# Ten value rows of an expert sum go from the first block's feed-forward network to GpSimd beside the first latent mixer

## The chip, the cores and the metric

One core of a Trainium2 chip. The time is the device time of one execution of the program in microseconds; the kernel before took 2988.73 us (median of three runs, 2986.16 to 2989.93). All data are 32-bit floats.

## The reference, cut to what matters

A first block (two layers of a hybrid mixer and a convolutional feed-forward network, "FFN") works on a stream `x` of 256 tokens. A second block (two layers) has a latent stream, which starts from the first block's result, and a context stream `h_ctx` of 256 tokens, which does not. The context stream ends its first layer with an expert layer (`peer`), and only its keys and values of the second layer are used afterwards.

```python
def peer(h, w_pq, sub_keys, u_tab, v_tab):
    ...            # each token: 8 heads x 16 picked experts = 128 rows of u_tab and v_tab
    def chunk(args):
        hc, ec, wc = args                                     # 128 tokens
        u = jnp.take(u_tab, ec, axis=0)
        act = jax.nn.gelu(jnp.einsum('cd,ced->ce', hc, u), approximate=False)
        v = jnp.take(v_tab, ec, axis=0)
        return jnp.einsum('ce,ced->cd', (act * wc).astype(h.dtype), v)

# second block, layer 0, context stream:
h_ctx = h_ctx + cg1 * merge_groups(oc_attn, oc_conv, ...)
h_ctx = h_ctx + cg2 * peer(modulate(h_ctx, csh2, cs2), ...)
# second block, layer 1, context stream: keys and values from modulate(h_ctx, ...)
```

What matters here is the last sum of `chunk` for the second 128 tokens of the context (the "second context tile"): 128 value rows a token, each of 1024 numbers, weighted and added up.

## The kernel before, in words

**Order of the work.** The context stream's first layer comes first, up to the picked expert numbers. Then come the first block's two layers, and its engines' gaps carry the context's expert layer "beside": layer 0 of the first block carries the first context tile, layer 1 the second. Then come the two layers of the latent stream. Every engine has its own program, written out by hand in order, and semaphores join them.

**Beside the first block.** One row of every token's list is 128 partitions by 1024 numbers, gathered by one indirect DMA that GpSimd issues (`first_pool`, L2524) into a ring of ten slots (eight of `ROWS`, two of `ACC`). VectorE (DVE) uses the rows in turn: 128 dot products (`dots`, L2316), then the value sums (`sums`, first L2326, then L2329, one instruction a row: total = row x coefficient + total, into `H[:, 0]`). GpSimd fetches row n when row n - 10 has been used.

**The FFN.** Eleven pairs of column groups. A pair is an up product on TensorE (PE, L2117), a depthwise convolution of three taps on DVE (L2472, L2474), a Gelu on ScalarE, a product on DVE (L2484) that frees the down product (L2127). In DVE's program `rows_beside` stands between a pair's taps and its L2484, so the down product of pair i waits for the rows put beside pair i. `SUMS` says how many rows each of the pairs 2 to 9 gets. The weights of a pair, two up loads and one down load of 1 MB, are loaded by SyncE's queue (SP) some two pairs ahead.

**Rows left over.** The last 26 (`LEFT`) of the second tile's 128 rows are not summed beside the FFN: 5 behind the first tile's norm, 3 in the head of the latent stream and 18 at the start of the first latent layer (`left_sums`, L1269). Their fetches (`left_fetch`, L416) reuse the `ROWS` slots.

**First latent mixer.** After the left fetches GpSimd builds 31 diagonal matrices for a convolution (`stream_pool`, L1208: 128 by 128 each, 16 of them in `CT` and, after the last of TensorE's input products, 15 in `XT`) and then waits for the first picks of the latent expert layer, whose rows it fetches in pairs (L2882). DVE runs the other three quarters of the 31-tap convolution (L1339, L1341, three instructions of 128 by 256 a tap) between the maxima of the attention heads (L1421), then norms, then the search for the picks. `rot_ready` is DVE's signal that queries and keys are rotated and that the cached context keys and values in `KV` have been copied.

**The sum's use.** SP stores `H[:, 0]` to DRAM, and late in the first latent layer's expert loop (row 200 of 256, `keys_dve` step 0, L2594) DVE takes it from there for the second layer's context keys. `FG` is a buffer for the final gain that is filled only at the end of the program.

Of the kernel before, what the change touches and what calls it, by code (L numbers as in the profile page):

```python
# [23 lines left out]
ALU = mybir.AluOpType  # L24
# [3 lines left out]
P = 128  # L28
D = 1024
# [65 lines left out]

LEFT = 26
LEFT_FIRST, LEFT_SECOND = 5, 8


FOUND = [(0, 0, 1), (0, 1, 2)] + [(t, 2 * q, 2 * q + 2) for t in range(TT) for q in range(4) if t + q]  # L100
# [94 lines left out]
def program(nc, A, out):  # L195
    with ExitStack() as ctx:
# [15 lines left out]
        raw_loaded = sem("raw_loaded")  # L212
        small_loaded = sem("small_loaded")
        gains_loaded = sem("gains_loaded")
        x_loaded = sem("x_loaded")
        cleared = sem("cleared")
        consts_loaded = sem("consts_loaded")
        mod_read = sem("mod_read")
# [6 lines left out]
        beside_used = sem("beside_used")  # L225
        ctx_loaded = sem("ctx_loaded")
        tables_loaded = sem("tables_loaded")
        final_loaded = sem("final_loaded")
        final_ready = sem("final_ready")
        out_stored = sem("out_stored")  # L230

# [171 lines left out]
            n += l * 2 * PICKS  # L403
            engine.wait_ge(row_landed[n % BESIDE], 16 * (n // BESIDE + 1))

        def left_slot(i):
            return i if i < RING else 2 + (i - RING) % (RING - 2)

        def left_in(engine, i):
            slot = left_slot(i)  # L410
            beside = (L * 2 * PICKS - LEFT - 1 - slot) // BESIDE + 1
            engine.wait_ge(row_landed[slot], 16 * (beside + (1 if i < RING else 2 + (i - RING) // (RING - 2))))

        def left_fetch(i):
            m = PICKS - LEFT + i
            nc.gpsimd.indirect_dma_start(  # L416
                ROWS[:, left_slot(i), :], None, one_by_one, bass.IndirectOffsetOnAxis(IDXV[L - 1][:, m:m + 1], 0),
            ).then_inc(row_landed[left_slot(i)], 16)

        def mod_half(g):  # L420
            s0 = {LOWER: 0, UPPER: 2}[MOD_HOME[g]]
# [772 lines left out]
        def stream_pool(pool, s, groups, B, left=False):  # L1194

            if left:
                for i in range(LEFT):
                    if i >= RING:
                        pool.wait_ge(left_used, i - RING + 3)
                    else:  # L1200
                        last = L * 2 * PICKS - LEFT - 1
                        pool.wait_ge(beside_used, last - (last - left_slot(i)) % BESIDE + 1)
                    left_fetch(i)
            pool.wait_ge(s.cols_ready, 1)
            for k in range(TAPS2):
                if k in (0, 16):
                    pool.wait_ge(s.groups_done, groups.of(*{0: ("xT", TT - 1, 1), 16: ("u", 7)}[k]))
                nc.gpsimd.tensor_scalar(diag(k), ident, B["COLC"][:, 3, k:k + 1], None, ALU.mult).then_inc(s.diag_ready, 1)  # L1208

        def norm_steps(dve, s, link):  # L1210
            cur = {"stat": 0}
# [52 lines left out]
        def left_sums(dve, i0, i1):  # L1264
            for i in range(i0, i1):
                m = PICKS - LEFT + i
                left_in(dve, i)
                dve.wait_ge(*((left_used, i) if i else (beside_used, L * 2 * PICKS - LEFT)))
                nc.vector.scalar_tensor_tensor(H[:, 0, :], ROWS[:, left_slot(i), :], COEF[:, 0, m:m + 1], H[:, 0, :], ALU.mult, ALU.add  # L1269
                                               ).then_inc(left_used, 1)  # L1270

# [385 lines left out]
        with ExitStack() as ph:  # L1657
# [150 lines left out]
            def context_sp(sp):  # L1808
# [35 lines left out]
                sp.wait_ge(s.groups_done, groups.of("pq", TT - 1, 1))  # L1844
                mod_load(sp, 8)
                mod_stored_to(sp, 5)
                sp.dma_start(X[:], x_dram).then_inc(x_loaded, 16)
                sp.wait_ge(s.groups_done, groups.of("ps", TT - 1, 1, 1))
                sp.wait_ge(layers[0].stored, 16)
                bias_sp(sp)  # L1850
# [70 lines left out]
        with ExitStack() as ph:  # L1921
# [45 lines left out]
            NPC = len(PROJ_CH)  # L1967
            EARLY, TURNED, PER_HEAD, LATE = 42, 6, 2, 24
            DOTS = [8, 12, 12]
            SUMS = [[15] * 8, [13] * 3 + [12] * 5]  # L1970
            BEHIND = 2

            PROJ_ORDER = [(c, t) for t in range(TT) for c in range(3)] + [(c, t) for c in range(3, NPC) for t in range(TT)]
# [3 lines left out]
            def first_pe(pe):  # L1977
                for l in range(L):
                    s, groups = layers[l], of_first[l]
                    banks = Banks(pe, [0, 1, 2, 3])  # L1980
                    if l == 0:
                        pe.wait_ge(cleared, 1)
                        pe.wait_ge(layers[1].act_out_ready, 1 + TT)
                        pe.wait_ge(layers[1].weights_spread, TT)
                        pe.wait_ge(x_loaded, 16)
                    else:
                        pe.wait_ge(cleared, 2)
                    pe.wait_ge(raw_loaded, 16 * 2 * (l + 1))
# [309 lines left out]
            def first_dve(dve):  # L2298
# [4 lines left out]
                for l in range(L):  # L2303
# [186 lines left out]
                    dve.wait_ge(s.rows_loaded, 32)  # L2490
                    for t in range(TT):
                        if t:
                            sums(PICKS - (LEFT if l else 0) - taken["sums"])
                            if l:
                                left_sums(dve, 0, LEFT_FIRST)
                        dve.wait_ge(s.groups_done, groups.of(*(("down_first",), ("down", PAIRS - 1))[t]))
                        norm(t, lambda n: PS[:, 4 + 2 * t + n, :], 3 + t, D)
                        if t == 0 and l + 1 < L:
                            dve.wait_ge(cleared, 2)
                            columns(l + 1)  # L2500
                        if l + 1 == L:
                            latent_dve_head(dve, t)

            def first_pool(pool):
                for l in range(L):
                    fetches = 2 * PICKS - (LEFT if l else 0)
                    for n in range(fetches):
                        if l == 0 and n == 2:
                            pool.wait_ge(raw_loaded, 16 * 2)
# [79 lines left out]
        def keys_dve(dve, s, link, groups, B, statistic, inverse, step):  # L2589
            k4 = KVS[:, :, 0:KVW].rearrange("p t (h d) -> p t h d", h=KVH)  # L2590
            if step == 0:
                dve.wait_ge(keys_loaded, 16 * 6)

                link(nc.vector.tensor_tensor(KS, KS, KGATE.rearrange("p (o d) -> p o d", o=1).to_broadcast([P, TT, D]), ALU.mult))  # L2594
                link(nc.vector.tensor_tensor(KX, KX, KS, ALU.add))
                for t in range(TT):
# [45 lines left out]
        with ExitStack() as ph:  # L2642
            B = stream_buffers(ph, True)
            SCALE = B["SCALE"]
            FG = sbuf("FG", [P, D], at=ph)
            of_layer = [Groups() for _ in range(L)]

            def latent_pe(pe):
# [49 lines left out]
            def latent_sp(sp):  # L2698
                for l in range(L):
                    s, groups = layers[l], of_layer[l]  # L2700

                    def before():
                        if l == 0:
                            sp.wait_ge(beside_used, L * 2 * PICKS - LEFT)
# [17 lines left out]
                sp.dma_start(FG[:], A["final_g_2"].rearrange("(o n) -> o n", o=1).to_broadcast([P, D])).then_inc(final_loaded, 16)  # L2722
# [72 lines left out]
            def latent_dve(dve):  # L2795
                def final(t):
                    r = norms[L - 1][1](8 + t, 1)
                    if t == 0:
                        dve.wait_ge(final_loaded, 16)
# [206 lines left out]
```

## Time and profile before

| | |
|---|---|
| three timed runs | 2986.16, 2988.73, 2989.93 us |
| profiled execution, first to last instruction (span) | 2956.6 us |
| median of the runs less the span | 32.1 us |
| busy: PE, DVE, GpSimd (POOL), ScalarE (ACT) | 83%, 71%, 38%, 28% of the span |
| DMA, mean over the span | 351 GB/s |
| mean granted TensorE clock | 0.910 |

The profile has no time of its own execution other than the span; what lies around the span is taken from the runs. "Idle before" in its rows is the engine's idle time ahead of an instruction, and the arrow names what ended it. L numbers are lines of the kernel before.

### The profile page before, as it was taken

What the parts mean: (1) busy time and instruction counts of PE and PEld (TensorE: products, weight loads), DVE (VectorE), ACT (ScalarE), POOL (GpSimd) and SP (SyncE); (2) the same over time, 40 slices, a digit from 0 to 9 for tenths busy, and PEclk for the clock granted to TensorE, in tenths of its full rate; (3) what the DMA queues carried; (4) which work ended last, traced back from release to release, by engine and by line L of the source; (5) the groups of instructions that cost most, each with busy time, mean ns of one, the idle gap of its engine ahead of it and who ended that gap; (6) DMA issues with size and microseconds to landing.
All of it is one profiled execution on the core that took longest, in us unless ns stands there. A gap on an engine that the chain in (4) does not pass through costs nothing.

```text
span 2956.6 us, 27829 instructions
## 1 busy us (share of the span) xinstructions
PE 2457.2 (83%) x8610; PEld 1390.2 (47%) x8610; DVE 2104.7 (71%) x4478; ACT 819.5 (28%) x2274; POOL 1124.3 (38%) x1121
## 2 busy tenths in 40 slices
PE   6995897987897989888799787778897897877776
PEld 4664464765556566565444333323374443333322
DVE  1659479788888978787777677754376776777654
ACT  1231111000012000023444333334324443443443
POOL 1100444766554666470233333333211333333332
PEclk9988887998996999999999899899998998999999
DMA  8348999999999999980799999999732998999998
GB/s 348 147 182 346 368 415 362 379 410 412 408 396 362 404 410 413 383 299 1 284 399 410 368 420 416 414 411 386 322 117 101 363 416 359 420 418 419 414 420 336
DMA packets 183478, 1038.89 MB, mean 351 GB/s; under 512 B 26971, under 2 KB 28978, under 8 KB 99876
## 3 DMA queue, kind: packets, MB, share of 16 engines
q0 software_dynamic: 147456, 805.37, 67.6%
q1 hardware_dynamic: 35292, 230.38, 19.5%
q8 instruction: 70, 1.15, 0.2%
q10 hardware_dynamic: 584, 1.36, 0.1%
q14 instruction: 76, 0.62, 0.1%
HBM read 1032.60 MB, written 4.44 MB: 351 GB/s over the span
## 4 chain that ended last, share of the span: by engine, by line
DMA 32%; PE 27%; DVE 26%; issue 7%; POOL 4%; ACT 4%; SPq 0%; ACTq 0%; DVEq 0%; POOLq 0%
DMA W<-in_peer_uv,IDX 14%; PE PS L2693 13%; PE PS L333 9%; DMA ROWS<-in_peer_uv,IDX 8%; DMA ROWS<-in_peer_uv,COEF 3%; DVE ROWS L1341 3%; DVE ROWS L2316 3%; POOL ROWS L2524 3%; DVE W L2829 2%; DMA ROWS<-in_peer_uv,IDXV 2%; DVE PROD L2329 1%; DMA G<-in_peer_uv,IDX 1%; PE PS L2127 1%; PE PS L469 1%; PE PS L2117 1%
## 5 line engine op out<-in xcount | busy, mean ns | idle before, releaser
L2693 PE MATMUL PS<-W,SCALE 128*128 128x512 f32 x1712 | 840.5, 638 | 219.6 <-ACT SCALE L2777 219.5
L2829 DVE CUSTOM_DVE_ANT_0 W<-W,PS 128x1024 f32<-128x1024 f32 x428 | 515.2, 1219 | 336.4 <-DMA W<-in_peer_uv,IDX 335.0
L2882 POOL DMA_INDIRECT W<-in_peer_uv,IDX x428 | 408.0, 953 | 684.6 <-PE PS L2693 667.0
L2693 PEld LDWEIGHTS PS<-W,SCALE 128*128 128x128 f32 x1712 | 332.0, 203 | 707.9 <-issue 706.4
L2524 POOL DMA_INDIRECT ROWS<-in_peer_uv,IDX x206 | 219.8, 1067 | 401.1 <-DVE IDX L1638 150.3
L2117 PE MATMUL PS<-XT,W 128*128 128x256 f32 x1408 | 307.2, 379 | 0.0
L2117 PEld LDWEIGHTS PS<-XT,W 128*128 128x128 f32 x1408 | 267.7, 190 | 45.5 <-issue 10.1
L2770 ACT ACTIVATE DOT<-DOT 128x1 f32<-128x1 f32 x512 | 103.6, 202 | 651.5 <-DVE DOT L2829 644.2
L333 PE MATMUL PS<-W,XT 128*128 128x512 f32 (+2 forms) x576 | 222.1, 548 | 10.8 <-ACT XT L948 5.7
L333 PE MATMUL PS<-XT,W 128*128 128x128 f32 (+1 forms) x1344 | 218.2, 323 | 3.7 <-ACT XT L1061 3.7
L2777 ACT ACTIVATE SCALE<-C,COEF 128x128 f32<-128x128 f32 x512 | 205.6, 402 | 49.4 <-PE PS L2693 2.7
L2316 DVE CUSTOM_DVE_ANT_0 ROWS<-ROWS,PS 128x1024 f32<-128x1024 f32 x154 | 183.0, 1218 | 48.8 <-DMA ROWS<-in_peer_uv,IDX 46.3
L333 PEld LDWEIGHTS PS<-XT,W 128*128 128x128 f32 x1344 | 200.7, 194 | 26.8 <-issue 6.7
L333 PEld LDWEIGHTS PS<-W,XT 128*128 128x128 f32 x576 | 109.7, 201 | 121.0 <-issue 109.6
L2773 ACT ACTIVATE COEF<-DOT,WGT 128x1 f32<-128x1 f32 x512 | 150.9, 295 | 48.3 <-ACT DOT L2770 0.8
L333 PE MATMUL PS<-W,CT 128*128 128x512 f32 x320 | 147.9, 619 | 6.9 <-ACT CT L1112 4.2
L2329 DVE SCALAR_TENSOR_TENSOR PROD<-ROWS,COEF,PROD 128x1024 f32<-128x1024 f32 x102 | 131.0, 1284 | 30.6 <-DMA ROWS<-in_peer_uv,COEF 21.2
L2524 POOL DMA_INDIRECT ROWS<-in_peer_uv,COEF x102 | 114.8, 1126 | 57.5 <-DVE PROD L2329 30.8
L2329 DVE SCALAR_TENSOR_TENSOR H<-ROWS,COEF,H 128x1024 f32<-128x1024 f32 x81 | 104.0, 1284 | 24.2 <-DMA ROWS<-in_peer_uv,IDXV 17.5
L1341 DVE SCALAR_TENSOR_TENSOR ROWS<-ROWS,COLC 128x256 f32<-128x256 f32 x270 | 115.5, 482 | 2.1
L2524 POOL DMA_INDIRECT ROWS<-in_peer_uv,IDXV x82 | 95.2, 1161 | 56.1 <-DVE H L2329 33.2
L2127 PE MATMUL PS<-W,PROJ 128*128 128x512 f32 x160 | 84.1, 686 | 33.6 <-DVE PROJ L2484 33.6
(407 smaller groups left out, 3127.4 us busy)
## 6 DMA issues: line engine op xcount, KB each, us to landing
W<-in_w_up SPq DMA_DIRECT2D x44, 1024.0 KB, 12.1
W<-in_w_in SPq DMA_DIRECT2D x21, 2048.0 KB, 11.1
W<-in_w_mod SPq DMA_DIRECT2D x7, 4096.0 KB, 12.7
W<-in_w_down SPq DMA_DIRECT2D x22, 1024.0 KB, 8.0
W<-in_peer_wq SPq DMA_DIRECT2D x6, 2048.0 KB, 9.1
W<-in_w_o SPq DMA_DIRECT2D x6, 2048.0 KB, 9.6
W<-in_w_out SPq DMA_DIRECT2D x4, 2048.0 KB, 11.7
W<-in_peer_uv,IDX POOLq DMA_INDIRECT x428, 12.7
```

The source lines that it names most:

```text
L333: ins = nc.tensor.matmul(PS[:, b, cols[0]:cols[1]], lhs(k), rhs(k), start=start and k == 0, stop=stop and k == n_k - 1)
L1341: ins = nc.vector.scalar_tensor_tensor(B["U"][:, j, :], B["PAD"][:, j, k:k + S], tap, B["U"][:, j, :], ALU.mult, ALU.add)
L2117: ins = nc.tensor.matmul(PS[:, 2 * r + half, j * S:(j + 1) * S], up_half(i, half)[:, k, j * P:(j + 1) * P], XT[:, k, :], start=(k == 0), s ...
L2127: ins = nc.tensor.matmul(PS[:, 4 + 2 * t + n, :], HG[r][:, j, t * P:(t + 1) * P], wslot(2 + r, 2, D)[:, j, n * 512:(n + 1) * 512], start=F ...
L2316: nc.vector.tensor_tensor_reduce(beside_slot(l, m), beside_slot(l, m), h, 1.0, 0.0, ALU.mult, ALU.add, DOT[:, 0, m:m + 1]).then_inc(beside ...
L2329: nc.vector.scalar_tensor_tensor(total, slot, coef, total, ALU.mult, ALU.add).then_inc(beside_used, 1)
L2524: nc.gpsimd.indirect_dma_start(beside_slot(l, n), None, one_by_one, bass.IndirectOffsetOnAxis(index[:, n % PICKS:n % PICKS + 1], 0),).then ...
L2693: ins = nc.tensor.matmul(PS[:, SUMS2[t] + h, :], SCALE[:, n % NSCALE, :], v_of(n)[:, h * 512:(h + 1) * 512], start=m == 0, stop=m == PICKS ...
L2773: nc.scalar.activation(COEF[:, t, one], DOT[:, t, one], ACT.Copy, scale=WGT[:, t, one]).then_inc(s.coef_ready, 1)
L2777: nc.scalar.activation(SCALE[:, n % NSCALE, :], ident, ACT.Copy, scale=COEF[:, t, one]).then_inc(s.scale_ready, 1)
L2829: nc.vector.tensor_tensor_reduce(u_of(n), u_of(n), h_of(t), 1.0, 0.0, ALU.mult, ALU.add, DOT[:, t, m:m + 1]).then_inc(s.rows_used, 1)
L2882: nc.gpsimd.indirect_dma_start(pair_slot(n), None, in_pairs, bass.IndirectOffsetOnAxis(IDX[:, t, m:m + 1], 0),).then_inc(pair_landed[fetch ...
```

## The change

Ten more rows of the second context tile (`POOLED`) leave `sums`: 92 instead of 102 rows are summed beside the FFN of the first block's layer 1, and the pairs get 12, then seven times 11 rows, where they had three times 13 and five times 12. GpSimd fetches and sums these ten itself, behind the 31 diagonals and ahead of the latent expert loop, in three slots (two in `KV`, one in `PROJ2`): for each row a multiply by the coefficient and, from the second on, an add to a total that is kept in `FG`. DVE adds that total in `keys_dve` step 0 with one new instruction. Two semaphores are renamed into others to make room, and the counts of landed rows follow.

```diff
+POOLED, POOLED_SLOTS = 10, 3
+BESIDE_ROWS = L * 2 * PICKS - LEFT - POOLED
...
+        def pooled_row(B, j):
+            return (KV[:, 0:D], KV[:, D:2 * D], B["PROJ2"][:, D:2 * D])[j % POOLED_SLOTS]
+
+        def pooled_fetch(B, j):
+            m = PICKS - LEFT - POOLED + j
+            nc.gpsimd.indirect_dma_start(
+                pooled_row(B, j), None, one_by_one, bass.IndirectOffsetOnAxis(IDXV[L - 1][:, m:m + 1], 0),
+            ).then_inc(row_landed[j % POOLED_SLOTS], 16)
+
+        def pooled_sums(pool, s, B):
+            total = B["FG"][:]
+            pool.wait_ge(s.rot_ready, 1)
+            for j in range(POOLED_SLOTS - 1):
+                pooled_fetch(B, j)
+            for j in range(POOLED):
+                if j:
+                    pool.wait_ge(pooled, j)
+                if j + POOLED_SLOTS - 1 < POOLED:
+                    pooled_fetch(B, j + POOLED_SLOTS - 1)
+                slot, m = j % POOLED_SLOTS, PICKS - LEFT - POOLED + j
+                pool.wait_ge(row_landed[slot], 16 * (ROWS_LANDED[slot] + j // POOLED_SLOTS + 1))
+                coef = COEF[:, 0, m:m + 1]
+                if j == 0:
+                    nc.gpsimd.tensor_scalar(total, pooled_row(B, j), coef, None, ALU.mult).then_inc(pooled, 1)
+                else:
+                    nc.gpsimd.tensor_scalar(pooled_row(B, j), pooled_row(B, j), coef, None, ALU.mult).then_inc(pool_scaled, 1)
+                    pool.wait_ge(pool_scaled, j)
+                    nc.gpsimd.tensor_tensor(total, pooled_row(B, j), total, ALU.add).then_inc(pooled, 1)
+            pool.wait_ge(pooled, POOLED)
...
             for k in range(TAPS2):
...
                 nc.gpsimd.tensor_scalar(diag(k), ident, B["COLC"][:, 3, k:k + 1], None, ALU.mult).then_inc(s.diag_ready, 1)
+            if left:
+                pooled_sums(pool, s, B)
...
-            SUMS = [[15] * 8, [13] * 3 + [12] * 5]
+            SUMS = [[15] * 8, [12] + [11] * 7]
...
-                            sums(PICKS - (LEFT if l else 0) - taken["sums"])
+                            sums(PICKS - (LEFT + POOLED if l else 0) - taken["sums"])
...
-                    fetches = 2 * PICKS - (LEFT if l else 0)
+                    fetches = 2 * PICKS - (LEFT + POOLED if l else 0)
...
                 dve.wait_ge(keys_loaded, 16 * 6)
-
+                dve.wait_ge(pooled, POOLED)
+                link(nc.vector.tensor_tensor(KS[:, L - 1, :], KS[:, L - 1, :], B["FG"][:], ALU.add))
```

## Rows read from the trace of the kernel before

**Rows 1.** The page's head: span; busy time, share and instructions by engine.
```profile
span 2956.6 us, 27829 instructions
PE 2457.2 (83%) x8610; PEld 1390.2 (47%) x8610; DVE 2104.7 (71%) x4478; ACT 819.5 (28%) x2274; POOL 1124.3 (38%) x1121
```

**Rows 2.** PE in time, FFN of layer 1: start, duration, instruction, idle before.
```profile
1050.27 7.11 PE L2127 MATMUL PS<-W,PROJ 128*128 128x512 f32 x16 [2.99 <-DVE PROJ L2484]
...
1191.53 8.80 PE L2127 MATMUL PS<-W,PROJ 128*128 128x512 f32 x16 [4.40 <-DVE PROJ L2484]
...
1213.98 7.03 PE L2127 MATMUL PS<-W,PP 128*128 128x512 f32 x16
...
1234.66 7.03 PE L2127 MATMUL PS<-W,PROJ 128*128 128x512 f32 x16
```

**Rows 3.** What PE waited for, 990 to 1260 us: total, times, longest.
```profile
PE PS L2127 <- DVE PROJ L2484: 9.9, 3, 4.4
PE PS L2127 <- DVE PP L2484: 7.7, 3, 4.0
```

**Rows 4.** Stretches: length, busy us (instructions) by engine, clock, DMA share, GB/s.
```profile
1166.00:1191.00 25.00, 21.13 (x82) 15.12 (x80) 18.09 (x20) 1.22 (x2) 13.41 (x12) 1.00 1.02 412
...
1330.00:1371.00 41.00, 35.94 (x187) 25.33 (x186) 40.06 (x91) 13.02 (x32) 0.00 (x0) 0.99 0.00 1
1371.00:1418.00 47.00, 38.95 (x164) 24.29 (x162) 28.05 (x69) 22.12 (x47) 0.03 (x1) 0.90 0.00 1
```

**Rows 5.** DMA from 1050 to 1191 us: bytes; issues, KB, us to landing.
```profile
DMA packets 13362, 58.14 MB, mean 412 GB/s; under 512 B 1486, under 2 KB 1486, under 8 KB 11053
...
W<-in_w_up SPq DMA_DIRECT2D x12, 1024.0 KB, 13.6
W<-in_w_down SPq DMA_DIRECT2D x6, 1024.0 KB, 8.0
ROWS<-in_peer_uv,IDXV POOLq DMA_INDIRECT x62, 14.2
```

**Rows 6.** What DVE waited for, 1050 to 1192 us, the longest.
```profile
DVE H L2329 <- DMA ROWS<-in_peer_uv,IDXV: 17.5, 9, 2.5
```

**Rows 7.** DVE in time: eight value sums in one run.
```profile
1081.22 11.01 DVE L2329 SCALAR_TENSOR_TENSOR H<-ROWS,COEF,H 128x1024 f32<-128x1024 f32 x8
```

**Rows 8.** GpSimd in time: the last diagonals, then the first fetch of the latent layer.
```profile
1318.90 10.85 POOL L1208 TENSOR_SCALAR XT<-C,COLC 128x128 f32<-128x128 f32 x15 [6.06 <-PE PS L333]
1417.97 1.00 POOL L2882 DMA_INDIRECT ROWS<-in_peer_uv,IDX  x1 [88.22 <-DVE EI L1640]
```

**Rows 9.** GpSimd in time: the first diagonals of the context mixer, early on.
```profile
37.94 9.32 POOL L1208 TENSOR_SCALAR CT<-C,COLC 128x128 f32<-128x128 f32 x16 [37.51 <-DVE COLC L1787]
```

**Rows 10.** Two meetings of a DVE and a GpSimd instruction, in time.
```profile
1324.32 0.59 DVE L1341 SCALAR_TENSOR_TENSOR ROWS<-ROWS,COLC 128x256 f32<-128x256 f32 x1
...
1324.01 0.87 POOL L1208 TENSOR_SCALAR XT<-C,COLC 128x128 f32<-128x128 f32 x1
...
1296.70 1.28 DVE L1269 SCALAR_TENSOR_TENSOR H<-ROWS,COEF,H 128x1024 f32<-128x1024 f32 x1 [0.46 <-DVE H L1269]
...
1296.69 1.68 POOL L1208 TENSOR_SCALAR CT<-C,COLC 128x128 f32<-128x128 f32 x1
```

**Rows 11.** The taps, 1323.9 to 1330.2 and 1330.3 to 1371 us: ns min/median/max.
```profile
L1341 DVE SCALAR_TENSOR_TENSOR ROWS<-ROWS,COLC x12: 470/484/593, 1323.9 to 1329.7; 128x256 f32<-128x256 f32 x12
...
L1341 DVE SCALAR_TENSOR_TENSOR ROWS<-ROWS,COLC x78: 474/479/485, 1330.8 to 1369.8; 128x256 f32<-128x256 f32 x78
```

**Rows 12.** The chain that ended last, 1322 to 1371 us, by line.
```profile
by line: DVE ROWS L1341 69.9%; DVE NMAX L1421 16.9%; issue 9.6%; DVE ROWS L1339 2.2%; PE PS L804 1.3%; PE PS L765 0.9%; DVEq L1420 0.0%
```

**Rows 13.** DVE in time: the first use of a fetched pair of rows.
```profile
1423.73 1.22 DVE L2829 CUSTOM_DVE_ANT_0 ROWS<-ROWS,PS 128x1024 f32<-128x1024 f32 x1 [5.96 <-DMA ROWS<-in_peer_uv,IDX]
```

**Rows 14.** The chain, 1940 to 2000 us, in time: start, length, what.
```profile
1962.36 2.22 DVE ROWS L2594
...
1975.80 18.28 PE PS L2693 x40
```

More of the change, by code:

```diff
@@ L97, with left_slot @@
 LEFT_FIRST, LEFT_SECOND = 5, 8
+POOLED, POOLED_SLOTS = 10, 3
+BESIDE_ROWS = L * 2 * PICKS - LEFT - POOLED
+def left_slot(i):
+    return i if i < RING else 2 + (i - RING) % (RING - 2)
+ROWS_LANDED = [len(range(i, BESIDE_ROWS, BESIDE)) + sum(left_slot(j) == i for j in range(LEFT)) for i in range(BESIDE)]
 FOUND = [(0, 0, 1), (0, 1, 2)] + [(t, 2 * q, 2 * q + 2) for t in range(TT) for q in range(4) if t + q]
@@ L214, in program @@
         gains_loaded = sem("gains_loaded")
-        x_loaded = sem("x_loaded")
         cleared = sem("cleared")
@@ L227, in program @@
         tables_loaded = sem("tables_loaded")
-        final_loaded = sem("final_loaded")
+        pooled = sem("pooled")
+        pool_scaled = sem("pool_scaled")
         final_ready = sem("final_ready")
@@ L404, in beside_in @@
             engine.wait_ge(row_landed[n % BESIDE], 16 * (n // BESIDE + 1))
-        def left_slot(i):
-            return i if i < RING else 2 + (i - RING) % (RING - 2)
         def left_in(engine, i):
             slot = left_slot(i)
-            beside = (L * 2 * PICKS - LEFT - 1 - slot) // BESIDE + 1
+            beside = (BESIDE_ROWS - 1 - slot) // BESIDE + 1
             engine.wait_ge(row_landed[slot], 16 * (beside + (1 if i < RING else 2 + (i - RING) // (RING - 2))))
@@ L1200, in stream_pool @@
                     else:
-                        last = L * 2 * PICKS - LEFT - 1
+                        last = BESIDE_ROWS - 1
                         pool.wait_ge(beside_used, last - (last - left_slot(i)) % BESIDE + 1)
@@ L1267, in left_sums @@
                 left_in(dve, i)
-                dve.wait_ge(*((left_used, i) if i else (beside_used, L * 2 * PICKS - LEFT)))
+                dve.wait_ge(*((left_used, i) if i else (beside_used, BESIDE_ROWS)))
                 nc.vector.scalar_tensor_tensor(H[:, 0, :], ROWS[:, left_slot(i), :], COEF[:, 0, m:m + 1], H[:, 0, :], ALU.mult, ALU.add
@@ L1846, in context_sp @@
                 mod_stored_to(sp, 5)
-                sp.dma_start(X[:], x_dram).then_inc(x_loaded, 16)
+                sp.dma_start(X[:], x_dram).then_inc(ctx_loaded, 16)
                 sp.wait_ge(s.groups_done, groups.of("ps", TT - 1, 1, 1))
@@ L1984, in first_pe @@
                         pe.wait_ge(layers[1].weights_spread, TT)
-                        pe.wait_ge(x_loaded, 16)
+                        pe.wait_ge(ctx_loaded, 2 * 16)
                     else:
@@ L2644, in program @@
             SCALE = B["SCALE"]
-            FG = sbuf("FG", [P, D], at=ph)
+            FG = B["FG"] = sbuf("FG", [P, D], at=ph)
             of_layer = [Groups() for _ in range(L)]
@@ L2703, in before @@
                         if l == 0:
-                            sp.wait_ge(beside_used, L * 2 * PICKS - LEFT)
+                            sp.wait_ge(beside_used, BESIDE_ROWS)
                         else:
@@ L2721, in latent_sp @@
                             first_load(sp, c, L + l + 1)
-                sp.dma_start(FG[:], A["final_g_2"].rearrange("(o n) -> o n", o=1).to_broadcast([P, D])).then_inc(final_loaded, 16)
+                sp.dma_start(FG[:], A["final_g_2"].rearrange("(o n) -> o n", o=1).to_broadcast([P, D])).then_inc(tables_loaded, 16)
                 for t in range(TT):
@@ L2798, in final @@
                     if t == 0:
-                        dve.wait_ge(final_loaded, 16)
+                        dve.wait_ge(tables_loaded, 3 * 16)
                     nc.vector.scalar_tensor_tensor(X[:, t, :], X[:, t, :], r[:, 0:1], FG[:], ALU.mult, ALU.mult).then_inc(final_ready, 1)
```

## The prediction

> **What bounds the kernel now.** I read the page's head first [rows 1]: no engine is busy all the time (PE 83%, DVE 71%, GpSimd 38%), so what an edit is worth depends on the stage it lies in. Two stages are touched, and they have different limits.
>
> The first is the FFN of the first block's layer 1. PE in time [rows 2] shows a down product every 20.7 us where nothing is missing (1234.66 less 1213.98), but before others PE sits idle until DVE's L2484: 2.99 us ahead of 1050.27, 4.40 us ahead of 1191.53. In all PE waits 9.9 + 7.7 = 17.6 us for L2484 [rows 3]. DVE is late because a row had not landed: 17.5 us behind the `ROWS` slots alone [rows 6]. And rows land late because the DMA engines are full: a busy share of 1.02 at 412 GB/s [rows 4], 58.14 MB between 1050 and 1191 us [rows 5]. So this stage is bound by bytes, not by DVE's arithmetic.
>
> The second is the first latent mixer. From 1330 to 1371 us the DMA moves 1 GB/s, GpSimd does nothing and DVE is busy 40.06 of 41 us [rows 4]. The chain that ended last runs through DVE's taps (69.9%) and the maxima between them (16.9%) [rows 12]. Here DVE is the bound, and GpSimd is free: it idles 88.2 us between its last diagonal, which ends at 1329.75, and the first fetch of the latent expert loop at 1417.97 [rows 8].
>
> **The rows taken out of the FFN.** A row is 128 x 1024 x 4 bytes, 0.524 MB. DVE's price for its sum is 11.01 / 8 = 1.38 us [rows 7], but since DMA is the limit, I count bytes. Six pairs with sums lie between 1050 and 1191 us; they need 3 x 13 + 3 x 12 = 75 rows, and with the change 12 + 5 x 11 = 67. The eight missing rows are 4.19 MB, at 412 GB/s 10.2 us. The upper bound is PE: once it no longer waits, nothing more is to be had. Its 17.6 us hold the 2.99 us behind the last dot products, which the change leaves alone [rows 2]; 14.6 us remain. The lower bound is nothing, if other transfers fill what is freed. That is unlikely: the fetches of the left rows still wait for their slots, and the weight loads (12 and 6 of 1 MB [rows 5]) for PE's progress. A pair with 11 rows and three loads of 1 MB needs 8.91 MB, 21.6 us, against PE's 20.7, so DMA remains the limit by a little, which also says that not all of the 14.6 comes. I take 10.2. The last two rows of the ten leave pairs from 1213.98 on, in which PE did not wait [rows 2]; they give nothing. What follows (norms, left rows, input products) keeps its order and moves forward whole.
>
> **The rows put on GpSimd: is GpSimd in time?** The trace has no GpSimd arithmetic wider than 128 columns. Undisturbed, a multiply of 128 columns takes 9.32 / 16 = 0.58 us [rows 9]. For 1024 columns that is 0.58 us if all of it is start-up, and 4.66 us if it grows with the columns. The meetings of the next part split it: 0.11 us for reading 128 columns, 0.47 us fixed. That makes 0.47 + 8 x 0.11 = 1.35 us for a multiply and, with two operands through one reader, 0.47 + 16 x 0.11 = 2.23 us for an add. Each also waits for the DVE instruction in flight, 0.87 - 0.58 = 0.29 us [rows 9, 10]. With a fetch of 1.00 us and some 0.3 us around it [rows 8], a row is 1.3 + 1.35 + 2.23 + 0.58 = 5.5 us, ten are 55 us. They start when the first row has landed: a fetched pair is first used 5.8 us after its issue [rows 8, 13], so at 1329.75 + 5.8 = 1335.5. The end is then at about 1390, 27 us before the first latent fetch is wanted. Queued behind these waits in GpSimd's program is only that fetch, and who waits for it is DVE's first dot product of the expert loop. So GpSimd itself hides the sums; the ten gathers hide behind an idle DMA [rows 4].
>
> **The rows put on GpSimd: what they do to DVE.** Two rows of one moment show the price [rows 10]. While a diagonal was built, a tap took 0.59 us instead of 0.48 (the median with no GpSimd work beside it is 479 ns, and none of those 78 is over 485; with diagonals the longest is 593 [rows 11]), and the diagonal took 0.87. The other way round, a diagonal that started with a DVE sum of 1.28 us took 1.68, so it sat out nearly the whole sum. I read that as: the one that reads first makes the other wait until it has read all. The Trainium skill, "SBUF — State Buffer", § Who interferes with whom, has the same as a rule and speaks against this change: a VectorE instruction with two inputs in SBUF and a GpSimd instruction that reads SBUF share an interface, the first to issue gets it for the whole instruction, and the other fully blocks. By that rule the trace agrees, as far as 128 columns go.
>
> A diagonal holds DVE 0.59 - 0.48 = 0.11 us for 128 columns. For 1024 columns I scale with the columns read: a multiply 0.88 us, an add of two operands 1.76 us, together 10 x 0.88 + 9 x 1.76 = 24.6 us. All of it falls into the taps: at 1335.5 these have 35 us to run, and while GpSimd works its 55 us DVE gets 55 - 24.6 = 30 of them. Every tap has two inputs in SBUF and is on the chain, so the delay counts in full. The lower end is nothing, or 0.11 us for each of the 19 instructions, 2.1 us, if a long read lets DVE in between; the upper end is the whole instruction, 10 x 1.35 + 9 x 2.23 = 33.6 us. A relief of 1 to 3 us is possible where a read falls into a maximum (17% of the chain), which reads PSUM. I take 24.6, the value nearest to rows 10. By the Trainium skill, "GPSIMD Engine Reference", § 3.1 Elementwise — side-by-side cycle accounting, a GpSimd add costs 2.6 cycles an element at 1.2 GHz, an estimate of 2.2 us held for each add; the time would come out some 4 us above mine.
>
> **The rest.** DVE's new add at row 200: half of L2594, which is 2.22 us for twice the width and stands on the chain, with PE's backlog of 18.28 us behind it [rows 14]: 1.1 us, and no cover. The wait ahead of it is long met. SP stores the smaller sum as before. Renamed semaphores: nothing.
>
> **Sum.** -10.2 + 24.6 + 1.1 = +15.5 us. Span 2956.6 + 15.5 = 2972.1; with the 32.1 us between the median and the span, 3004.2 us. The trace belongs to an execution near the median of 2988.73; three runs differ by 3.8 us, and 0.2% (6 us) is about what a measurement of this kernel can tell from no change.
>
> **Rivals.**
> - *A long GpSimd read does not hold DVE* (the other side). Then each instruction costs what one meeting costs now: -10.2 + 2.1 + 1.1 = -7.0, 2981.7 us; with all of PE's 14.6 us and no hold at all 2975.2. For it: the trace shows holds only at 128 columns, where one cannot tell a whole read from one piece of it. Against: the diagonal that sat out a DVE sum of 1024 columns. It decides below 9.1 us of hold, 0.48 us for each of 19 instructions, where I expect 1.3 on average. Chance 25%.
> - *Half of it holds* (many reads fall into maxima and hand-overs): -10.2 + 12.3 + 1.1 = +3.2, 2991.9 us. 10%.
> - *GpSimd becomes the bound.* If its time grows with the columns all through, a row is 1.3 + 4.66 + 9.32 + 0.58 = 15.9 us, ten end at about 1494; the first fetch, wanted at 1418 + 24.6, is 52 us late, +67 us, 3056 us. Against: only 0.11 of 0.58 us is seen to hold anything. 3%.
> - *The FFN gives nothing*, because other transfers take the freed time: +25.7, 3014.6 us. Against: full DMA and fewer bytes in it. 5%.
> - *My forecast:* 57%; its own range is a hold of 18 to 33 us with a gain of 8 to 14.6, so 2993 to 3015 us.
>
> **Numbers.** Faster by over 0.2%: nearly all of the first rival and a little of the second, 0.25. Within 0.2%: most of the second rival and the low edge of my forecast, 0.14. Slower: 0.61. The range must reach to the first rival: 2978 to 3016 us leaves out GpSimd as the bound, the best of the first rival and the edge of the fourth, about 13%.
>
> **What would show it.** FFN: PE's waits for L2484 fall from 17.6 to about 7 us, the first product of the latent stream starts some 10 us earlier, DMA still full. Mixer: L1341 instructions of 1 to 2.5 us among those of 0.48, the tap loop 20 to 30 us longer, GpSimd busy some 50 us behind its diagonals, its first latent fetch still waiting for DVE's picks. I am wrong if taps keep their 0.48 us beside a GpSimd multiply or add, if these last well over 2.5 us and are the last to end, or if PE's waits in the FFN stay.

## The result and the profile after

The changed kernel takes 3002.66 us (median of five runs, 2993.5 to 3005.02) and the kernel before, beside it on the same chip, 2986.16 us (five runs, 2981.78 to 2989.93). The ratio is 1.0054, 95% interval 1.0038 to 1.0070: slower by 0.54%, some 16 us. The forecast was 3004.2 us.

The profiled execution has a span of 3000.9 us and a time of its own of 3002.76 us, so only 1.9 us lie around a span. The 32.1 us that the table ahead of the prediction shows between span and runs are thus not work around the program: the profiled execution of before was some 30 us shorter than that kernel's usual ones. A second profile of the kernel before (span 2984.8, its own time 2986.95 us; the first experiment below) is nearer to them, and the comparisons from here on are made with that one.

**First block's FFN.** What PE waited for from 990 to 1260 us, in the second profile of before (total, times, longest):

```profile
PE PS L2127 <- DVE PP L2484: 10.0, 2, 6.1
...
PE PS L2127 <- DVE PROJ L2484: 3.7, 2, 3.5
```

and in the kernel after, where L2484 has become L2523 and the down product L2166:

```profile
PE PS L2166 <- DVE PP L2523: 5.6, 2, 4.5
PE PS L2166 <- DVE PROJ L2523: 1.2, 1, 1.2
```

These answer to [rows 3]: 13.7 us of waiting have become 6.8. The work that [rows 4] shows from 1166 to 1191 us comes some 21 us later in this profile. The DMA is as full there, and PE stands still for 1.2 of the 25 us, where it stood for 3.9 (length; PE, PEld, DVE, ACT, POOL busy; clock, DMA share, GB/s):

```profile
1187.00:1212.00 25.00, 23.83 (x88) 16.39 (x87) 19.03 (x22) 1.81 (x3) 12.40 (x11) 1.00 1.02 412
```

When PE's 8610 matmuls are paired in order, the one that starts at 1088.4 us in the second profile of before starts 2.7 us later in after, and the one at 1236.6 us starts 9.3 us earlier. So the FFN gave 12.0 us between those two. Of these, 7.8 us are waits (13.5 us became 5.7) and 4.2 us are PE's own work (134.9 us became 130.7). Behind waits of 6.09 and 3.88 us the second profile of before shows the first seven and six matmuls of a down product starting every 0.85 us, and the others every 0.43 us; after has four such slow ones, behind its one long wait. The granted clock (the number before the DMA share) is 0.50 there, the level of 1.2 GHz, and 1.00 behind them:

```profile
1101.00:1105.00 4.00, 3.64 (x5) 1.61 (x6) 3.89 (x8) 0.63 (x1) 0.82 (x1) 0.50 1.03 410
...
1108.00:1120.00 12.00, 12.00 (x50) 9.05 (x49) 11.16 (x9) 0.59 (x1) 9.26 (x10) 1.00 1.01 410
```

**First latent mixer.** The 90 long taps (L1380 of after; L1341 before), as minimum, median and maximum in ns, in the second profile of before:

```profile
L1341 DVE SCALAR_TENSOR_TENSOR ROWS<-ROWS,COLC x90: 470/479/592, 1350.2 to 1396.0; 128x256 f32<-128x256 f32 x90
```

and in after, to be read beside [rows 11]:

```profile
L1380 DVE SCALAR_TENSOR_TENSOR ROWS<-ROWS,COLC x90: 471/480/2580, 1339.6 to 1414.8; 128x256 f32<-128x256 f32 x90
```

The median has stayed; the maximum has gone from 0.59 to 2.58 us. Exactly 19 taps are longer than 0.6 us, as many as GpSimd has multiplies and adds, and together they take 29.1 us more than at 0.48 us each. From the first maximum to the thirteenth the tap loop takes 77.3 us where it took 48.05. GpSimd in time (start, duration, line, idle before), which answers to [rows 8]:

```profile
1354.01 1.25 POOL L431 DMA_INDIRECT KV<-in_peer_uv,IDXV  x1 [0.27 <-POOL FG L450]
1355.29 2.86 POOL L452 TENSOR_SCALAR KV<-KV,COEF 128x1024 f32<-128x1024 f32 x1
1358.24 2.37 POOL L454 TENSOR_TENSOR FG<-KV,FG 128x1024 f32<-128x1024 f32 x1
1360.89 1.01 POOL L431 DMA_INDIRECT KV<-in_peer_uv,IDXV  x1 [0.27 <-POOL FG L454]
...
1409.36 2.58 POOL L454 TENSOR_TENSOR FG<-KV,FG 128x1024 f32<-128x1024 f32 x1
1465.99 1.01 POOL L2922 DMA_INDIRECT ROWS<-in_peer_uv,IDX  x1 [54.06 <-DVE EI L1679]
```

A row takes 6.65 us, and GpSimd is through at 1411.9, 54 us ahead of the first latent fetch, which DVE's picks set off, as before. Two taps of the same moment, which answer to the meetings of [rows 10]:

```profile
1355.03 1.68 DVE L1380 SCALAR_TENSOR_TENSOR ROWS<-ROWS,COLC 128x256 f32<-128x256 f32 x1
...
1358.33 2.57 DVE L1380 SCALAR_TENSOR_TENSOR ROWS<-ROWS,COLC 128x256 f32<-128x256 f32 x1
```

The second met the add of 1358.24 and ended at 1360.90, 0.29 us behind the end of that add. The first met the multiply of 1355.29 and ended at 1356.71, 1.4 us after the multiply had begun and 1.4 us before it ended; the taps behind it, still beside that multiply, take their usual time. At seven other multiplies the long tap ends the same 1.4 us after the multiply's start. By the profile's starts the tap of 1355.03 had begun 0.3 us ahead of its multiply and was held all the same; five other taps had begun 0.4 to 0.7 us ahead of theirs.

The first latent fetch moved from 1446.67 us in the second profile of before to 1465.99, +19.3 us. At the end of the program +16.1 are left.

### The profile page after: what moved, and what is told of

It reads as the page before. It is cut to its first block, busy times and chain, and to the rows that moved or that the text cites. A ratio compares the mean times of both kernels' runs of the same rounds, so it can differ in the third digit from the quotient of the medians.

```text
span 3000.9 us, 27832 instructions
## 1 busy us (share of the span) xinstructions
PE 2477.9 (83%) x8610; PEld 1403.4 (47%) x8610; DVE 2121.7 (71%) x4469; ACT 819.2 (27%) x2274; POOL 1171.4 (39%) x1140
## 4 chain that ended last, share of the span: by engine, by line
PE 32%; DMA 27%; DVE 25%; issue 8%; POOL 4%; ACT 4%; SPq 0%; ACTq 0%; DVEq 0%; POOLq 0%
DMA W<-in_peer_uv,IDX 14%; PE PS L342 12%; PE PS L2733 12%; DMA ROWS<-in_peer_uv,IDX 4%; DVE ROWS L1380 4%; DMA ROWS<-in_peer_uv,COEF 3%; POOL ROWS L2563 3%; DVE W L2869 2%; DVE ROWS L2355 2%; PE PS L2166 2%; PE PS L2156 2%; DVE PROD L2368 1%; DMA G<-in_peer_uv,IDX 1%; PE PS L506 1%; DMA ROWS<-in_peer_uv,IDXV 1%
## 5 line engine op out<-in xcount | busy, mean ns | idle before, releaser
L2563 POOL DMA_INDIRECT ROWS<-in_peer_uv,IDX x206 | 213.5, 1037 | 407.5 <-DVE IDX L1677 150.5
L342 PE MATMUL PS<-W,XT 128*128 128x512 f32 (+2 forms) x576 | 230.3, 559 | 25.6 <-issue 18.5
L2817 ACT ACTIVATE SCALE<-C,COEF 128x128 f32<-128x128 f32 x512 | 205.6, 402 | 48.2 <-PE PS L2733 0.8
L1380 DVE SCALAR_TENSOR_TENSOR ROWS<-ROWS,COLC 128x256 f32<-128x256 f32 x270 | 144.8, 591 | 2.1
L2166 PE MATMUL PS<-W,PP 128*128 128x512 f32 x192 | 91.9, 635 | 26.3 <-DVE PP L2523 26.3
L2563 POOL DMA_INDIRECT ROWS<-in_peer_uv,IDXV x74 | 88.7, 1198 | 49.9 <-DVE H L2368 30.3
L2368 DVE SCALAR_TENSOR_TENSOR H<-ROWS,COEF,H 128x1024 f32<-128x1024 f32 x73 | 93.8, 1284 | 20.1 <-DMA ROWS<-in_peer_uv,IDXV 13.7
## 6 DMA issues: line engine op xcount, KB each, us to landing
W<-in_w_out SPq DMA_DIRECT2D x4, 2048.0 KB, 10.4
```

Source lines behind the costliest of these rows:

```text
L342: ins = nc.tensor.matmul(PS[:, b, cols[0]:cols[1]], lhs(k), rhs(k), start=start and k == 0, stop=stop and k == n_k - 1)
L1380: ins = nc.vector.scalar_tensor_tensor(B["U"][:, j, :], B["PAD"][:, j, k:k + S], tap, B["U"][:, j, :], ALU.mult, ALU.add)
L2166: ins = nc.tensor.matmul(PS[:, 4 + 2 * t + n, :], HG[r][:, j, t * P:(t + 1) * P], wslot(2 + r, 2, D)[:, j, n * 512:(n + 1) * 512], start=F ...
L2368: nc.vector.scalar_tensor_tensor(total, slot, coef, total, ALU.mult, ALU.add).then_inc(beside_used, 1)
L2563: nc.gpsimd.indirect_dma_start(beside_slot(l, n), None, one_by_one, bass.IndirectOffsetOnAxis(index[:, n % PICKS:n % PICKS + 1], 0),).then ...
L2817: nc.scalar.activation(SCALE[:, n % NSCALE, :], ident, ACT.Copy, scale=COEF[:, t, one]).then_inc(s.scale_ready, 1)
```

## Experiments

The ratios are those of each kernel to runs of the kernel before on the same chip in the same series: 2984.75 us (12 runs) for the first four kernels, 2986.52 us (35 runs) for the next four, 2984.51 us (20 runs) for the last two.

### Is the profile of before a usual execution?

The kernel before, unchanged.

> The kernel before once more, for one more profile. The profile of before has a span of 2956.6 us, the changed kernel's 3000.9; 24 us of these 44 arise between 830 and 905 us, where PE in the changed kernel's trace pauses among its input products, ahead of all changed work. If such pauses belong to most executions of either kernel, this span is near 2984 and has pauses of some 25 us in all at that place or another; if the changed program text causes them, the span is near 2957 and PE has none there.

Measured: 2986.95 us, span 2984.8 us. The stretch where it differs from the first profile lies at the start of the first block's layer 1, far from the change. PE's input products from 780 to 930 us (busy, mean ns, idle before), in the first profile of before:

```profile
L333 PE MATMUL PS<-W,XT 128*128 128x512 f32 x160 | 70.6, 603 | 0.8 <-ACT XT L2221 0.8
```

and in the second:

```profile
L333 PE MATMUL PS<-W,XT 128*128 128x512 f32 x160 | 80.0, 650 | 13.3 <-issue 12.6 <-ACT XT L2221 0.8
```

9.4 us more work and 12.5 us more standing still, for no reason that the profile shows ("issue"). After has the same (14.2 us of it), and so have the nine further profiles below, 8.1 to 16.0 us. The pauses belong to usual executions of every version, so they are no part of what the change did. What causes them stays open.

### The two halves of the change, each by itself

Without GpSimd's part (the output lacks the ten rows):

```diff
-            if left:
-                pooled_sums(pool, s, B)
...
-                dve.wait_ge(pooled, POOLED)
-                link(nc.vector.tensor_tensor(KS[:, L - 1, :], KS[:, L - 1, :], B["FG"][:], ALU.add))
```

> Leaves out the ten rows altogether (neither fetched nor summed, and the late add is gone), so it shows the FFN's side alone. Theory (GpSimd's reads hold the taps, the FFN gains): 10 to 14 us faster than before, some 2973 us, tap loop 48 us as before. Rival (the loss is the pauses at the start of the first block's layer 1, brought by the changed text): slower than before by about 10 us. Rival (the FFN gives nothing): as before.

Measured: 2968.9 us, ratio 0.9953 (0.9936 to 0.9969), so -9 to -19 us; by the medians -15.9 us, more than the 10 to 14 us expected. No tap is long, the loop takes 48.05 us.

Without the FFN's part: the ten rows are summed beside the FFN as before, and GpSimd sums them once more; that second sum is not used.

```diff
-BESIDE_ROWS = L * 2 * PICKS - LEFT - POOLED
+BESIDE_ROWS = L * 2 * PICKS - LEFT
...
-            SUMS = [[15] * 8, [12] + [11] * 7]
+            SUMS = [[15] * 8, [13] * 3 + [12] * 5]
...
-                dve.wait_ge(pooled, POOLED)
-                link(nc.vector.tensor_tensor(KS[:, L - 1, :], KS[:, L - 1, :], B["FG"][:], ALU.add))
```

> Leaves the ten rows beside the FFN as before, and GpSimd fetches and sums them once more in the mixer; the late add is gone, so the result is the reference's. It shows the mixer's side alone. Theory (reads hold the taps): 27 to 32 us slower than before, some 3016 us, tap loop 77 instead of 48 us. Rival (pauses elsewhere): the tap loop at 48 us and the time within 3 us of before.

Measured: 3013.89 us, ratio 1.0104 (1.0087 to 1.0121), +26 to +36 us. Nineteen long taps again, 30.6 us too long in all, and a loop of 78.7 us:

```profile
L1380 DVE SCALAR_TENSOR_TENSOR ROWS<-ROWS,COLC x90: 470/480/2580, 1345.1 to 1421.7; 128x256 f32<-128x256 f32 x90
```

The gain of one half and the loss of the other, neither with the late add, add up to +13 us by the medians and +17 us by the ratios, near the change's +16.

### Which part of GpSimd's work holds DVE?

Only the ten gathers, no arithmetic, no late add (the output lacks the ten rows):

```diff
...
-                    nc.gpsimd.tensor_scalar(total, pooled_row(B, j), coef, None, ALU.mult).then_inc(pooled, 1)
...
-                    nc.gpsimd.tensor_scalar(pooled_row(B, j), pooled_row(B, j), coef, None, ALU.mult).then_inc(pool_scaled, 1)
-                    pool.wait_ge(pool_scaled, j)
-                    nc.gpsimd.tensor_tensor(total, pooled_row(B, j), total, ALU.add).then_inc(pooled, 1)
...
-                link(nc.vector.tensor_tensor(KS[:, L - 1, :], KS[:, L - 1, :], B["FG"][:], ALU.add))
```

> As the changed kernel, but GpSimd fetches the ten rows and sums none of them, and the late add is gone. Theory (arithmetic's reads hold the taps): as with the rows dropped, 10 to 14 us faster than before, tap loop 48 us. Rival (the gathers or the writing of their descriptors hold DVE): tap loop longer by 10 us or more and the time no better than before.

Measured: 2966.38 us, ratio 0.9941 (0.9922 to 0.9961); no long tap, a loop of 48.1 us. Gathers cost nothing here.

```profile
L1371 DVE SCALAR_TENSOR_TENSOR ROWS<-ROWS,COLC x90: 471/479/594, 1345.4 to 1391.3; 128x256 f32<-128x256 f32 x90
```

The gathers and the ten multiplies, without the adds and the late add (the output lacks the ten rows):

```diff
...
-                    pool.wait_ge(pool_scaled, j)
-                    nc.gpsimd.tensor_tensor(total, pooled_row(B, j), total, ALU.add).then_inc(pooled, 1)
...
-                link(nc.vector.tensor_tensor(KS[:, L - 1, :], KS[:, L - 1, :], B["FG"][:], ALU.add))
```

> The kernel after with GpSimd's ten gathers and ten multiplies, without its nine adds and without the late add (the output lacks the ten rows). It splits the hold between the two kinds of instruction. In the trace of the kernel after, 19 taps were long, 29 us in all; a tap that met an add lasted about 2.57 us, one that met a multiply 1.2 to 2.0 us though the multiply lasted 2.87 us. Theory 1 (a GpSimd instruction holds DVE only while it reads its operands, so a multiply of one operand holds about half as long as an add of two): ten long taps, 0.8 to 1.3 us too long each, 8 to 13 us in all; the time is some 10 us above that of the kernel with the gathers alone, a ratio to the kernel before of 0.996 to 0.999. Theory 2 (an instruction holds DVE for its whole length, whatever it reads): ten taps of about 2.9 us, 24 us too long in all, ratio 1.001 to 1.004. Theory 3 (it is only the add that holds, and the long taps at multiplies were the tail of an add): no excess, ratio 0.994 as with the gathers alone.

Measured: 2977.31 us, ratio 0.9983 (0.9966 to 1.0000). The 90 taps (with minimum, median and maximum) grew by 9.9 us, the loop to 58.0 us. Eight of the ten multiplies made a long tap, 1.34 to 2.03 us; the last two met a maximum, which reads PSUM, and no tap beside them is longer than 0.53 us:

```profile
L1375 DVE SCALAR_TENSOR_TENSOR ROWS<-ROWS,COLC x90: 472/478/2031, 1335.5 to 1391.3; 128x256 f32<-128x256 f32 x90
```

The adds alone on GpSimd; ScalarE multiplies, one row in each of the loop's steps 2 to 11:

```diff
+                        act.wait_ge(row_landed[slot], 16 * (ROWS_LANDED[slot] + j // POOLED_SLOTS + 1))
+                        nc.scalar.activation(B["FG"][:] if j == 0 else pooled_row(B, j), pooled_row(B, j), ACT.Copy, scale=COEF[:, 0, m:m + 1]).then_inc(pool_scaled, 1)
...
-                    nc.gpsimd.tensor_scalar(pooled_row(B, j), pooled_row(B, j), coef, None, ALU.mult).then_inc(pool_scaled, 1)
```

> ScalarE multiplies the ten rows (one row in each of the tap loop's steps 2 to 11), GpSimd does the gathers and the nine adds alone; the late add stays, the output is complete. Theory 1 (only reads hold): the nine adds hold 2.1 us each, 19 us, and the FFN's gain of 16 to 18 us is given back: ratio 1.000 to 1.002. Theory 2 (whole length): nine adds of 2.4 us, 21 us, nearly the same, ratio 1.001 to 1.003. Rival (ScalarE is what is late next: it waits for rows ahead of the exponentials, and the heads' products come late): over 1.004, with DVE waiting for ScalarE or PE in the tap loop. Together with the kernel of multiplies alone: if the excesses of the two add up to the 29 us of the kernel after, each instruction's hold is its own.

Measured: 2993.7 us, ratio 1.0014 (0.9994 to 1.0034). Nine long taps, 17.0 us too long in all; the loop takes 65.3 us:

```profile
L1377 DVE SCALAR_TENSOR_TENSOR ROWS<-ROWS,COLC x90: 471/478/2749, 1334.9 to 1398.0; 128x256 f32<-128x256 f32 x90
```

Spread over all of them, ten multiplies hold DVE for 0.99 us each, nine adds for 1.89 us each; 9.9 + 17.0 = 26.9 us against 29.1 with both together. The run of the multiplies decides for the first theory: a multiply's hold is about half an add's, though the multiply lasts longer. It excludes the theory of the whole instruction (24 us for the multiplies) and that of the add alone. In the run of the adds the first two theories lie too close to be told apart (19 and 21 us; 17.0 came). That reading is what holds is argued from this ratio, one operand against two; no run sets it apart from the rest of an instruction.

### Where else could GpSimd do it?

As after, but GpSimd's arithmetic starts when the taps have ended:

```diff
+            pool.wait_ge(s.conv_ready, 2)
             for j in range(POOLED):
```

> As the kernel after, but GpSimd's arithmetic waits for the end of the taps (the first two fetches do not). Ten rows of 5.8 to 6.6 us start when the taps end, so they are done 58 to 66 us later, while the first latent fetch is wanted 50 us after the taps. Theory 1: the tap loop keeps its 48 us; GpSimd is 8 to 15 us late for the first fetch, which now sets the end of the stage, and what DVE is held there is hidden beneath that; -17 of the FFN, +1 of the late add, +8 to +15: ratio 0.997 to 1.000. If holds in this stage add to it (its DVE instructions also read SBUF, and lie on the chain to the picks): over 1.001.

Measured: 2987.35 us, ratio 1.0007 (0.9992 to 1.0023): no different from the kernel before. The loop is back at 48.06 us, but from its end to the first latent fetch it is 64.9 us instead of 50.3. These 14.6 us lie in the first theory's 8 to 15, and the run doesn't decide between the two: GpSimd's last add ended at 1450.99 and DVE's picks at 1451.30, so either alone would have kept the fetch until about 1451 (GpSimd, then DVE, in time):

```profile
1448.65 2.34 POOL L455 TENSOR_TENSOR FG<-KV,FG 128x1024 f32<-128x1024 f32 x1
1452.06 1.01 POOL L2923 DMA_INDIRECT ROWS<-in_peer_uv,IDX  x1 [1.07 <-DVE EI L1680]
...
1451.06 0.23 DVE L1675 TENSOR_SCALAR IDX<-EI,BASE 128x16 int32<-128x16 f32 x1
```

That DVE is held here too, as the second theory says, its busy time from the loop's end to that fetch shows. It was, without GpSimd's part,

```profile
1386.00:1436.00 50.00, 41.62 (x158) 25.82 (x159) 28.74 (x71) 22.29 (x46) 0.00 (x0) 0.82 0.00 0
```

and here

```profile
1387.00:1452.00 65.00, 47.69 (x198) 30.48 (x198) 45.24 (x72) 23.93 (x52) 60.34 (x27) 0.81 0.22 65
```

16.5 us more for practically the same instructions (the third pair of numbers). Even a conversion of 32 columns, 0.18 us otherwise, was held beside the add of 1443.02:

```profile
1443.06 2.34 DVE L1645 CAST JF<-J 128x32 f32<-128x32 uint32 x1
```

### The sum without any GpSimd operand

ScalarE multiplies as above, and the adds are DMAs from SBUF to SBUF that add to the total:

```diff
-                    nc.gpsimd.tensor_tensor(total, pooled_row(B, j), total, ALU.add).then_inc(pooled, 1)
+                    nc.gpsimd.dma_start(total, pooled_row(B, j), accum_op=ALU.add).then_inc(pooled, 16)
```

> ScalarE multiplies the ten rows as in the kernel before this one, and the sum is made by nine DMAs from SBUF to SBUF that add to the total, issued by GpSimd, so no GpSimd instruction reads SBUF beside the taps; the late add stays, the output is complete. If the loss lies in what GpSimd's operands do to DVE alone: taps keep 0.48 us, the tap loop its 48 us, and the FFN's gain stays: ratio 0.994 to 0.996, faster than the kernel before and the kernel after. If sums beside the taps cost DVE whoever makes them (traffic in SBUF): long taps as before, ratio 1.000 or more. If the chain of fetch, multiply and adding DMA is too long for three slots (over 5 us a row): ScalarE waits for rows and the loop grows by the excess, some 10 us, ratio 0.998.

Measured: 2992.52 us, ratio 1.0024 (1.0006 to 1.0042). Not faster but slower than before by 0.24%, though no tap is long any more:

```profile
L1377 DVE SCALAR_TENSOR_TENSOR ROWS<-ROWS,COLC x90: 472/480/592, 1347.9 to 1399.1; 128x256 f32<-128x256 f32 x90
```

Its third case came true in kind, a chain too long for three slots; the price is higher than its ratio of 0.998 said. GpSimd's fetches in the loop come every 7.3 to 8.4 us (fetch, adding DMA, the wait for it):

```profile
1383.69 1.08 POOL L431 DMA_INDIRECT KV<-in_peer_uv,IDXV  x1 [6.43 <-DMA FG<-KV]
1384.72 1.01 POOL L444 DMA_DIRECT2D FG<-KV  x1
1391.38 1.03 POOL L431 DMA_INDIRECT KV<-in_peer_uv,IDXV  x1 [5.64 <-DMA FG<-KV]
1392.36 1.01 POOL L444 DMA_DIRECT2D FG<-PROJ  x1
```

ScalarE wants a row every 4 us and waits for it in front of its own work (its waits from 1340 to 1440 us; the multiply is L1158):

```profile
ACT KV L1158 <- DMA KV<-in_peer_uv,IDXV: 17.7, 5, 6.5
...
ACT PROJ L1158 <- DMA PROJ<-in_peer_uv,IDXV: 8.8, 2, 5.2
```

and who is late next is PE, and behind it DVE (its waits from 1300 to 1480 us):

```profile
DVE BN L1462 <- PE PS L833: 10.5, 1, 10.5
DVE NMAX L1457 <- PE PS L794: 8.1, 3, 5.4
```

The loop takes 54.6 us, and from its end to the first latent fetch it is 60.5 us instead of 50.3. So the gain had moved from a held DVE into a new wait. If that is all, it goes away when ScalarE takes a row only when it is there. The ten multiplies are spread: steps 3, 4, 6, 8 and 10 of the loop and five places behind it, meant to be at least 8 us apart (they came 4.6 to 9.2 us apart):

```diff
+                if i in (3, 4, 6, 8, 10):
+                    scaled_row((3, 4, 6, 8, 10).index(i))
...
             probs_turned(10)
+            scaled_row(5)
             branch_turned("O", 0)
...
                 silu(t)
+            scaled_row(6)
...
+            scaled_row(7)
             probs_turned(11)
...
             root(act, s, 1, 5, 1.0 / D, 1)
+            scaled_row(8)
             h_turned(0)
+            scaled_row(9)
```

> As the kernel with ScalarE's multiplies and adding DMAs, but ScalarE takes a row only when it has landed for some time: five rows in steps 3, 4, 6, 8 and 10 of the tap loop, five behind it, at least 8 us apart. In the kernel before this one a row went round in 7.45 us (an adding DMA 6.1 us from issue to landing, two issues of 1.0 us, waits), while ScalarE wanted one every 4 us and stood in its way: DVE waited 8.1 us for the maxima's scores and 10.5 us for the convolution's product. Theory 1 (that stall was all that cost the gain): ScalarE waits for no row, the tap loop keeps its 48 us with taps of 0.48 us, no wait of DVE on PE of over 2 us in it, and the gain of the FFN stays: ratio 0.993 to 0.996, faster than the kernels before and after. Rival 1 (the five rows behind the taps, 1.15 us of ScalarE each, lie on the chain to the picks): 2 to 6 us more, ratio 0.996 to 0.998. Rival 2 (the sum becomes late for the first latent fetch, which needs its slots): GpSimd ends after 1437 us, ratio over 0.998.

Measured: 2972.59 us (12 runs), ratio 0.9960 (0.9936 to 0.9983). The kernel after ran beside it:

> The kernel after once more, beside the kernel that it is to be compared with: ratio to the kernel before 1.004 to 1.007, 15 to 20 us above the kernel with the spread rows if that keeps the FFN's gain, under 5 us if it does not.

It took 3002.27 us, ratio 1.0068 (1.0042 to 1.0093); the spread version is 29.7 us faster than it, more than the 15 to 20 us expected, and beats both kernels. Its ratio of 0.9960 stands where the first theory (to 0.996) and the first rival (from 0.996: five multiplies on the path behind the taps) meet, so some us on that path are not excluded. Its taps, and the end of its sum in GpSimd's time:

```profile
L1385 DVE SCALAR_TENSOR_TENSOR ROWS<-ROWS,COLC x90: 472/479/594, 1339.8 to 1385.8; 128x256 f32<-128x256 f32 x90
```

```profile
1415.17 0.90 POOL L444 DMA_DIRECT2D FG<-PROJ  x1 [8.17 <-ACT PROJ L1154]
1420.58 0.86 POOL L444 DMA_DIRECT2D FG<-KV  x1 [4.50 <-ACT KV L1154]
1437.64 1.05 POOL L2927 DMA_INDIRECT ROWS<-in_peer_uv,IDX  x1 [16.20 <-issue]
```

ScalarE waits for no row (the arrows point the other way: GpSimd waits for ScalarE's multiply), the loop takes 48.2 us, and the last adding DMA, issued at 1420.58, has landed at 1425.1, some 12 us before the first latent fetch. An adding DMA landed 4.6 us after its issue here, 6.1 us in the crowded version (medians). The Trainium skill, "Collectives: The Full Stack", § Stop ④ — SDMA + CCE: where bytes move and the add happens, says that the DMA engines have an adder of their own, so that compute engines stay free; the taps of 0.48 us agree.

## Why the prediction came out right, and what in it did not

**The sum.** +15.5 us were forecast and +16.5 us came by the medians. So near a hit is in part luck: by the two halves' own runs -15.9 us stand against the forecast -10.2, and +29.1 us against +24.6, two misses of some 5 us that cancel.

**The FFN's gain, -10.2 us.** Right in place and a little small. Paired matmuls between 1088 and 1237 us give 12.0 us in after and 9.4 to 14.3 us in all nine profiles with the change's FFN, none (2.2 us more) where the rows stayed there. The upper bound of 14.6 us counted PE's waits alone; the slow matmuls behind them are a second cost, 4.2 of the 12.0 us. PE's waits for the down product fell to 6.8 us, where some 7 were forecast; the 17.6 us from which they were to fall are 13.7 in the second profile. The runs without GpSimd's part give 9 to 19 us. In their profiles another 10 us come between 2051 and 2405 us, at the end of the first latent expert loop and in the layer after it. On the second profile of before, the four changed kernels without the late add gain 9.4 to 10.7 us there, the six profiles with it 0.6 to 10.4; but the first profile of before gains 5.7 us too, and what sets that stretch stays open.

**The hold, +24.6 us.** The mechanism was right in what the sum needs: beside GpSimd's arithmetic DVE waits, each of the 19 instructions costs one long tap, and all of it counts on the path. That the one that reads first makes the other wait is not borne out for the multiplies: by the profile's starts, six of their ten taps had begun first. The size was 4.7 us too small: the loop grew by 29.3 us. By themselves a multiply costs 0.99 us (0.88 forecast, scaled from the 0.11 us of a 128-column diagonal [rows 10]) and an add 1.89 us (1.76); in after they cost 1.13 and 1.97 us.

**GpSimd's own time, 55 us.** Wrong: 66 us from the first fetch to the last add. The mis-sized term is the multiply, 1.35 us by the forecast and 2.87 us on the chip; the add's 2.23 us were near (2.34 to 2.58). The forecast built both from reading time and a fixed part, but a multiply of one operand lasts longer than an add of two. It cost nothing, since GpSimd had 54 us to spare. That a longer multiply didn't hold DVE longer is why this error stayed out of the sum.

**The rule of the whole instruction.** The Trainium skill, "SBUF — State Buffer", § Who interferes with whom, calls what DVE and GpSimd share an exclusive lock, which whoever issues first gets for the whole instruction. For the adds the trace agrees: the tap ends 0.3 us behind the add (2.57 us beside 2.37). For the multiplies the measurement decides otherwise: the tap ends 1.4 us into 2.87. Held for the whole instruction, the multiplies alone would have cost about 24 us (ten times 2.87 less the tap's own 0.48, an estimate); they cost 9.9.

**The late add, +1.1 us.** The new instruction lasts 1.22 us. Its weight on the path was not measured by itself; the two halves, which lack it, add up to 13 to 17 us where the change gives 16, so nothing points to more than a few us.

**What lies around the span, 32.1 us.** Wrong in kind: it is 1.9 us, and the profiled execution was an uncommonly short one. The forecast was saved by taking the difference from one trace and the base from the runs.

**The rivals.** That a long read doesn't hold DVE is refuted by 19 long taps, that half of it holds by the loop's 29.3 us, that the FFN gives nothing by the first half alone (the 3014.6 us of that rival should be 3014.4); GpSimd was not the bound. In the pair of traces +19.3 us show at the first latent fetch, 2.7 of them there before the FFN's gain began, and +16.1 at the end: some 3 us were given back in the expert loops, and where was not followed up.

## What to carry to other kernels

An idle engine beside a saturated one isn't free if the two hold each other up: price the move by what the busy engine loses for each instruction (here ten rows gave some 12 us where bytes were the limit and took 29 us where DVE was). Then look for hands beside which the busy engine keeps its time, here ScalarE and the adding DMAs (taps of 0.48 us), and place them so that no engine that works in order waits for their chain (ScalarE in the crowded version). One profile is one execution: know its own time before its span is put against a median.

## What the runs showed of the hardware

- GpSimd's multiply of 128x1024 numbers by a column took 2.85 to 3.19 us, mostly 2.87, its add of two such tiles 2.34 to 2.58 us. The Trainium skill, "GPSIMD Engine Reference", § 4.1 Engine selection, calls operations with one input roughly line-rate; here the one-input operation was the slower one.
- A DVE conversion with one input of 32 columns lasted 2.34 us beside one GpSimd add (of 1443.02, arithmetic behind the taps), while DVE's searches for maxima, one input too, kept their 0.3 us beside another (1430.97 to 1433.32).
- PE paused 8 to 16 us in the same input products in eleven of twelve profiles, whatever the kernel, and waited there for nothing that the profile shows.
